# A two-layer trunk on one core: router stage by token tile, remainder passes moved last, first feed-forward splits reordered

## The chip, the cores and the metric

The kernel runs on one core of a Trainium2 chip. The metric is the device time of one execution in microseconds (us), as a median over runs. A profile is one further execution in which every instruction is recorded.

## What is computed

A trunk of two residual layers over 256 tokens of width 1024 (batch 1). Cut to what matters here:

```python
for l in range(2):
    h = rms_norm(x, norm_mix_g[l])
    # four token mixers of h (convolution, pooling, stick-breaking attention, retention), each gated:
    merged = sum(sigmoid(h @ w_gate[l, i]) * (y_i @ w_branch[l, i]) for i in range(4))
    x = x + merged @ w_out[l]                         # the merge
    x = x + cross_attention(rms_norm(x), rms_norm(mem), xa_wq, xa_wkv, ..., xa_wo)   # attention output: o @ xa_wo
    h = rms_norm(x, norm_ffn_g[l])
    if l == 0:
        g, u = split(h @ ffn_w_gu); x = x + (silu(g) * u) @ ffn_w_down     # D_FF = 2816
    else:
        logits = h @ moe_router                       # 8 experts
        top_val, top_idx = top_k(logits, 2); w = softmax(top_val)
        x = x + sum over experts e of combine[:, e] * swiglu(h, w_gu[e], w_down[e])
```

All inputs and outputs are float32.

## The kernel before, in words

**Precision.** A product of float32 operands is made of three passes of TensorE: each operand is split into a rounded part (`_hi`) and a remainder (`_lo`), and helper `product` (lines 587 to 589) issues hi x hi, lo x hi and hi x lo. So every weight tile and every turned activation is first rounded by ScalarE (`w_hi`, `hT_hi`, `oT_hi`) and its remainder is then made by VectorE (`w_lo`, `hT_lo`, `oT_lo`). In a product the token operand is the one written `hT`, `oT` or `eT`.

**Weights.** They stream from memory in tiles of 128x1024: SyncE loads `raw`, ScalarE writes `w_hi` (lines 1203 and 1221), VectorE writes `w_lo` (lines 1618 and 1630), TensorE waits for it with `have` or `e_have`. There are six slots in the dense part; the expert part has fourteen raw buffers and seven split slots. The order of the splits among the other work is written out by hand on ScalarE and VectorE (`split_to`, `ahead`, `e_split_to`).

**Tokens.** There are TT = 2 token tiles of 128. An activation of 128 tokens x 1024 is turned on TensorE (helper `turn`, line 624) into two halves of columns; banks 0 and 1 hold the columns 0 to 511 of both tiles, banks 2 and 3 the columns 512 to 1023.

**Order.** Each engine runs one list of instructions written out by hand, and semaphores link the lists. Nothing reorders at run time.

**Merge** (both layers): the sum `merged` is turned, rounded into `hT_hi` (ScalarE line 1395, semaphore `gT_hi`), its remainder goes into `hT_lo` (VectorE line 1906, `gT_lo`), and the output projection starts with `streamed`, which waits for both parts by `parts`.

**Attention output** (both layers): `on` is turned (line 944), `oT_hi` and `oT_lo` are made for each token tile (lines 1451 and 1969), and two column halves (nb) of two token tiles are projected and added to `xs` (VectorE line 1986).

**First feed-forward unit** (layer 0): the residual is turned and split in four banks; TensorE needs banks 0 to 3 in turn (c = 0 to 3).

**Router stage** (layer 1, between the attention output and the first expert): the second column half of `xs` is turned; ScalarE sums squares (line 1503) and writes the float32 turned copy `hT_f` (line 1494); TensorE makes 16 small products to logits (line 1033); VectorE scales `xn` (line 2023), copies the logits (line 2028) and picks two experts per token (lines 2036 to 2045); TensorE counts tokens per expert (lines 1039 to 1043); VectorE makes positions and `sel` (line 2062), and TensorE gathers the rows of expert 0 by products of `xn_hi` and `xn_lo` with `sel` (line 1059). Then the expert passes start. `xn_lo` of token tile 0 is made by GpSimd (line 548), of tile 1 by VectorE (line 2050). Helper `keep_warm` (line 637) issues matmuls of 512 columns whose results nobody reads: 5 before the second half of the logits, 13 behind them, 4 behind the counts.

## Time and profile before

| | |
|---|---|
| Median of 3 runs | 1503.1 us (1502.52 to 1503.16) |
| The profiled execution's own time | 1506.35 us |
| Its span (first to last instruction) | 1504.5 us |
| TensorE matmul busy | 1489.5 us, 99% |
| VectorE busy | 1173.0 us, 78% |
| ScalarE busy | 1007.5 us, 67% |
| GpSimd busy | 80.7 us, 5% |
| Data moved | 427.92 MB, mean 284 GB/s |

How to read it: a busy share says how long an engine had an instruction in flight. TensorE's is near the whole span, and that includes matmuls whose results are not read and matmuls at half clock. Its matmul records overlap (each is longer than the distance to the next), so the distance between two starts is the cost of one. Times of the timeline are counted from the span's start. PEclk is the granted clock of TensorE: 1.00 is 2.4 GHz, 0.50 is 1.2 GHz.

### The profile page before, as it was taken

The numbers are of one execution on the slowest core, as the hardware profiler recorded it, in microseconds if no ns is written. First come the engines' busy times: TensorE is split into PE (matmuls) and PEld (weight loads), VectorE is DVE, ScalarE is ACT, GpSimd is POOL, SyncE is SP. The second block draws the span as 40 slices with busy tenths as digits, with TensorE's granted clock in tenths as the row PEclk, the third lists the DMA queues.
The fourth block names the chain that finished last, engine by engine and source line by source line (L and its number), as shares of the span: only waits on it lengthen the run. The fifth ranks groups of instructions, "written<-read, shape, count | busy, mean of one in ns | idle before, by whom it ended". The sixth has DMA issues, their size and how long they took to land.

```text
span 1504.5 us, 22615 instructions
## 1 busy us (share of the span) xinstructions
PE 1489.5 (99%) x7129; PEld 1217.9 (81%) x7129; DVE 1173.0 (78%) x1412; ACT 1007.5 (67%) x1270; POOL 80.7 (5%) x97
## 2 busy tenths in 40 slices
PE   9999999999999999999999999999999999999998
PEld 7788878788887778878888888888888888888887
DVE  5578786655545588786698889888898888888888
ACT  6574566544436574657677777777787777877775
POOL 2000210111100000210020000000000000000010
PEclk9999999999999999999899999999999999999999
DMA  9445452898855445565499989999999899998994
GB/s 330 154 149 184 163 197 78 278 346 291 314 174 185 151 141 181 180 206 190 163 357 408 409 303 402 393 345 411 342 380 396 336 409 360 356 409 323 410 405 167
DMA packets 168481, 427.92 MB, mean 284 GB/s; under 512 B 17424, under 2 KB 46304, under 8 KB 168256
## 3 DMA queue, kind: packets, MB, share of 16 engines
q1 hardware_dynamic: 159744, 397.18, 72.3%
q0 software_dynamic: 8640, 29.63, 5.2%
q8 instruction: 39, 0.64, 0.2%
q14 instruction: 58, 0.48, 0.1%
HBM read 402.62 MB, written 24.12 MB: 284 GB/s over the span
## 4 chain that ended last, share of the span: by engine, by line
PE 96%; DVE 2%; ACT 2%; issue 0%; DVEq 0%; ACTq 0%
PE G L587 15%; PE G L589 15%; PE G L588 15%; PE A L589 14%; PE A L587 14%; PE A L588 14%; PE T L1091 1%; PE A L624 1%; PE T L587 1%; PE T L589 1%; PE T L588 1%; PE T L643 1%; PE T L637 1%; ACT hT_hi L1265 1%; PE G L937 0%; PE T L1049 0%
## 5 line engine op out<-in xcount | busy, mean ns | idle before, releaser
L1618 DVE TENSOR_TENSOR w_lo<-raw,w_hi 128x1024 fp32r<-128x1024 f32 x218 | 269.8, 1255 | 110.0 <-ACT w_hi L1203 109.4
L1203 ACT ACTIVATE w_hi<-raw 128x1024 fp32r<-128x1024 f32 x218 | 226.6, 1058 | 180.6 <-PE G L589 130.5
L1630 DVE TENSOR_TENSOR w_lo<-raw,w_hi 128x1024 fp32r<-128x1024 f32 (+1 forms) x240 | 265.6, 1155 | 18.0 <-ACT w_hi L1221 17.9
L1221 ACT ACTIVATE w_hi<-raw 128x1024 fp32r<-128x1024 f32 (+1 forms) x240 | 232.8, 1009 | 37.4 <-PE A L589 34.4
L587 PE MATMUL G<-w_hi,hT_hi 128*128 128x512 f32 (+1 forms) x616 | 243.7, 396 | 3.5 <-DVE hT_lo L1906 2.0
L589 PE MATMUL G<-w_lo,hT_hi 128*128 128x512 f32 (+1 forms) x616 | 239.8, 389 | 0.0
L588 PE MATMUL G<-w_hi,hT_lo 128*128 128x512 f32 (+1 forms) x616 | 239.4, 389 | 0.0
L1630 DVE TENSOR_TENSOR w_lo<-spare_m,w_hi 128x1024 fp32r<-128x1024 f32 (+1 forms) x160 | 181.6, 1151 | 0.9
L1221 ACT ACTIVATE w_hi<-spare_m 128x1024 fp32r<-128x1024 f32 (+1 forms) x160 | 156.7, 1004 | 11.3 <-PE A L589 10.8
L587 PE MATMUL A<-w_hi,eT_hi 128*128 128x512 f32 (+1 forms) x396 | 150.9, 381 | 0.0
L589 PE MATMUL A<-w_lo,eT_hi 128*128 128x512 f32 (+1 forms) x396 | 149.1, 376 | 0.0
L588 PE MATMUL A<-w_hi,eT_lo 128*128 128x512 f32 (+1 forms) x396 | 149.0, 376 | 0.0
L588 PE MATMUL G<-w_hi,eT_lo 128*128 128x512 f32 (+1 forms) x384 | 144.4, 376 | 0.0
L589 PE MATMUL G<-w_lo,eT_hi 128*128 128x512 f32 (+1 forms) x384 | 144.2, 376 | 0.0
L587 PE MATMUL G<-w_hi,eT_hi 128*128 128x512 f32 (+1 forms) x384 | 144.2, 375 | 0.0
L587 PEld LDWEIGHTS G<-w_hi,hT_hi 128*128 128x128 f32 x616 | 115.7, 188 | 32.5 <-issue 3.1
L589 PEld LDWEIGHTS G<-w_lo,hT_hi 128*128 128x128 f32 x616 | 115.7, 188 | 26.7
L588 PEld LDWEIGHTS G<-w_hi,hT_lo 128*128 128x128 f32 x616 | 115.7, 188 | 25.6 <-issue 0.5
L587 PE MATMUL A<-w_hi,e_aT_hi 128*128 128x512 f32 x340 | 134.8, 396 | 0.0
L589 PE MATMUL A<-w_lo,e_aT_hi 128*128 128x512 f32 x340 | 134.3, 395 | 0.0
L588 PE MATMUL A<-w_hi,e_aT_lo 128*128 128x512 f32 x340 | 134.3, 395 | 0.0
L1630 DVE TENSOR_TENSOR w_lo<-spare_h,w_hi 128x1024 fp32r<-128x1024 f32 (+1 forms) x80 | 91.3, 1165 | 8.4 <-ACT w_hi L1221 7.4
(416 smaller groups left out, 2363.9 us busy)
## 6 DMA issues: line engine op xcount, KB each, us to landing
raw<-in_moe_w_gu SPq DMA_DIRECT2D x114, 512.0 KB, 7.8
spare_m<-in_moe_w_gu SPq DMA_DIRECT2D x71, 512.0 KB, 8.1
raw<-in_moe_w_down SPq DMA_DIRECT2D x70, 512.0 KB, 8.4
raw<-in_w_gate SPq DMA_DIRECT2D x128, 256.0 KB, 3.1
spare_m<-in_moe_w_down SPq DMA_DIRECT2D x49, 512.0 KB, 8.1
raw<-in_ffn_w_gu SPq DMA_DIRECT2D x88, 256.0 KB, 4.4
raw<-in_moe_w_gu SPq DMA_DIRECT2D x56, 384.0 KB, 5.3
raw<-in_w_in SPq DMA_DIRECT2D x80, 256.0 KB, 4.4
```

Source lines behind the costliest of these rows:

```text
L587: pe.matmul(dst, a_hi, b_hi, start=first, stop=False)
L588: pe.matmul(dst, a_lo, b_hi, start=False, stop=False)
L589: return pe.matmul(dst, a_hi, b_lo, start=False, stop=last)
L624: mm = pe.transpose(TB[b][:, (kt % 2) * 256 + tt * P:(kt % 2) * 256 + tt * P + P], src[:, tt, kt * P:kt * P + P], ident)
L637: pe.matmul(bank[:], w_hi[2][:, 0:P], w_hi[2][:, 0:512], start=True, stop=True)
L643: mm = pe.transpose(dst[:, c * SEQ + tt * P:c * SEQ + tt * P + P], src(tt, slice(c * P, c * P + P)), ident)
L1091: mm = pe.transpose(T[c // 4][:, (c % 4) * P:(c % 4) * P + P], e_act[:, c * P:c * P + P], ident)
L1203: nc.scalar.activation(w_hi[slot(k)][:], buffer[:], ACT.Copy).then_inc(hi_ready, 1)
L1221: nc.scalar.activation(e_whi[j][:, 0:width], e_raw[e_raw_slot(m)][:, 0:width], ACT.Copy).then_inc(hi_ready, 1)
L1265: ins = nc.scalar.activation(dst[:, kt, :], bank, ACT.Copy, scale=gain[:, kt:kt + 1])
L1618: v.tensor_tensor(w_lo[slot(k)][:], buffer[:], w_hi[slot(k)][:].bitcast(F32), ALU.subtract).then_inc(lo_ready, 1)
L1630: v.tensor_tensor(e_wlo[j][:, cols], e_raw[e_raw_slot(m)][:, cols], e_whi[j][:, cols].bitcast(F32), ALU.subtract).then_inc(lo_ready, 1)
```

## The change

Five places change. (1) Merge, both layers: the first of four weight tiles is run with the eight passes of the rounded token part first, waiting only for `gT_hi`, and the four passes with the token remainder last, behind a wait for `gT_lo`. (2) Attention output, both layers, nb = 0: the same for each token tile, four passes and then two. (3) Layer 0, VectorE: of five weight splits ahead of the remainders of banks 2 and 3, three now stand behind them. (4) Router stage: the second column half is turned, squared and copied for one token tile at a time; of four expert weight splits on VectorE one stands now between each pair of residual adds, one behind them, and one behind the read of the number of items. (5) Five `keep_warm` matmuls ahead of the second logits are gone, 13 behind the logits are 7; both `xn_lo` are made on GpSimd; the remainder of the first gathered half stands ahead of the small products of the combine weights.

```diff
--- before.py
+++ after.py
@@ GpSimd @@
-            pool.wait_ge(S("xn_hi"), 1)
-            pool.tensor_tensor(xn_lo[:, 0, :], xn[:, 0, :], xn_hi[:, 0, :].bitcast(F32), ALU.subtract).then_inc(S("xn_lo0"), 1)
+            for tt in range(TT):
+                pool.wait_ge(S("xn_hi"), tt + 1)
+                pool.tensor_tensor(xn_lo[:, tt, :], xn[:, tt, :], xn_hi[:, tt, :].bitcast(F32), ALU.subtract).then_inc(S(f"xn_lo{tt}"), 1)
@@ TensorE: new helpers @@
+            def rounded_first(banks, n, hi, tiles, kks):
+                wh = w_hi[slot(n)][:].rearrange("p (k n) -> p k n", k=2)
+                wl = w_lo[slot(n)][:].rearrange("p (k n) -> p k n", k=2)
+                for tt in tiles:
+                    for k, kk in enumerate(kks):
+                        a = hi[:, kk, tt * P:tt * P + P]
+                        pe.matmul(banks[tt][:], a, wh[:, k, :], start=(kk == 0), stop=False)
+                        pe.matmul(banks[tt][:], a, wl[:, k, :], start=False, stop=False)
+
+            def remainders(banks, n, lo, tiles, kks, last):
+                wh = w_hi[slot(n)][:].rearrange("p (k n) -> p k n", k=2)
+                for tt in tiles:
+                    for k, kk in enumerate(kks):
+                        mm = pe.matmul(banks[tt][:], lo[:, kk, tt * P:tt * P + P], wh[:, k, :], start=False,
+                                       stop=last and kk == kks[-1])
+                return mm
@@ TensorE: streamed(..., late=None) @@
+                    if c == 0 and late:
+                        for tt in range(TT):
+                            pe.wait_ge(*free[tt])
+                        rounded_first(banks, n, hi, range(TT), (0, 1))
+                        pe.wait_ge(*late)
+                        remainders(banks, n, lo, range(TT), (0, 1), False).then_inc(used, 1)
+                        continue
@@ TensorE: merge @@
-                    parts("gT", 4 * l + c + 1)
+                    if c:
+                        parts("gT", 4 * l + c + 1)
+                    else:
+                        pe.wait_ge(S("gT_hi"), 4 * l + 1)
...
-                streamed(base + OUT0, hT_hi, hT_lo, [(S("prod"), done), (S("prod"), done)], second_merged)
+                streamed(base + OUT0, hT_hi, hT_lo, [(S("prod"), done), (S("prod"), done)], second_merged,
+                         late=(S("gT_lo"), 4 * l + 1))
@@ TensorE: attention output @@
-                            parts("oT", TT * l + tt + 1)
+                            pe.wait_ge(S("oT_hi"), TT * l + tt + 1)
+                            rounded_first(G, n, oT_hi, (tt,), range(KB))
+                            pe.wait_ge(S("oT_lo"), TT * l + tt + 1)
+                            mm = remainders(G, n, oT_lo, (tt,), range(KB), True)
+                            mm.then_inc(S("xproj") if tt == 0 else used, 1)
+                            continue
@@ TensorE: router @@
-            for half_k in range(2):
-                if half_k:
-                    pe.wait_ge(S("xo_added"), 4 * DEPTH)
-                    turn(xs, (2, 3), S("xT"))
-                if half_k:
-                    e_have(0, E_SKIP)
-                    keep_warm(T[0], 5)
-                pe.wait_ge(S("rhT"), 2 * half_k + 2)
-                for tt in range(TT):
-                    for k in range(4 * half_k, 4 * half_k + 4):
-                        mm = pe.matmul(G[tt][:, 0:NE], hT_f32[:, k, tt * P:tt * P + P], rt[:, k, :],
-                                       start=(k == 0), stop=(k == KT - 1))
+            def turn_late(tt):
+                pe.wait_ge(S("xo_added"), 4 * (DEPTH - 1) + 3 + tt)
+                for kt in range(4, KT):
+                    mm = pe.transpose(TB[2 + tt][:, (kt - 4) * P:(kt - 4) * P + P], xs[:, tt, kt * P:kt * P + P], ident)
+                mm.then_inc(S("xT"), 1)
+
+            def logits_of(tt, k0):
+                for k in range(k0, k0 + 4):
+                    mm = pe.matmul(G[tt][:, 0:NE], hT_f32[:, k, tt * P:tt * P + P], rt[:, k, :],
+                                   start=(k == 0), stop=(k == KT - 1))
+                return mm
+
+            turn_late(0)
+            pe.wait_ge(S("rhT"), 2)
+            logits_of(0, 0)
+            turn_late(1)
+            logits_of(1, 0)
+            for tt in range(TT):
+                pe.wait_ge(S("rhT"), 3 + tt)
+                mm = logits_of(tt, 4)
             mm.then_inc(S("logits"), 1)
-            keep_warm(T[0], 13)
+            e_have(0, E_SKIP)
+            keep_warm(T[0], 7)
             pe.wait_ge(S("picked"), 1)
@@ ScalarE: router @@
-            half_squares(0)
+            half_squares(0, 0)
+            half_squares(0, 1)
             whole_turned((0, 1))
-            half_squares(1)
+            half_squares(1, 0)
+            late_turned(0)
+            half_squares(1, 1)
             act_e.wait_ge(S("squares_added"), 1)
             token_root(DEPTH - 1, FFN)
-            whole_turned((2, 3))
+            late_turned(1)
@@ VectorE: attention output of both layers @@
-                            e_split_to(0, E_SKIP + 2 + 2 * tt)
+                            e_split_to(0, E_SKIP + 1 + tt)
...
                 if l:
+                    e_split_to(0, E_SKIP + 3)
                     break
+                split_to(FF_N0 + 5)
+                rest_wide(hT_lo, hT_hi, gains(l, G_FFN), S("hT_hi"), 12 * l + 8, S("hT_lo"), (2, 3))
                 ahead(base + XO0 + 2)
-                rest_wide(hT_lo, hT_hi, gains(l, G_FFN), S("hT_hi"), 12 * l + 8, S("hT_lo"), (2, 3))
@@ VectorE: router @@
-            dve.wait_ge(S("xn_hi"), 2)
-            v.tensor_tensor(xn_lo[:, 1, :], xn[:, 1, :], xn_hi[:, 1, :].bitcast(F32), ALU.subtract).then_inc(S("xn_lo1"), 1)
-
...
+            e_split_to(0, E_SKIP + 4)
+            rest_gathered(0, (0,))
             dve.wait_ge(S("gap_exp"), 1)
...
-            rest_gathered(0, (0,))
             e_split_to(0, E_SKIP + E_WRING - 1)
```

TensorE at the merge of layer 0, before (`cst,merged` is the turning of the merged sum, `G` the bank of the output projection):

```order
L624 MATMUL A<-cst,merged 128x128 x8
L587 MATMUL G<-w_hi,hT_hi 128x512
L588 MATMUL G<-w_hi,hT_lo 128x512
L589 MATMUL G<-w_lo,hT_hi 128x512
L587 MATMUL G<-w_hi,hT_hi 128x512
L588 MATMUL G<-w_hi,hT_lo 128x512
L589 MATMUL G<-w_lo,hT_hi 128x512
L587 MATMUL G<-w_hi,hT_hi 128x512
```

and now:

```order
L651 MATMUL A<-cst,merged 128x128 x8
L605 MATMUL G<-w_hi,hT_hi 128x512
L606 MATMUL G<-w_lo,hT_hi 128x512
L605 MATMUL G<-w_hi,hT_hi 128x512
L606 MATMUL G<-w_lo,hT_hi 128x512
L605 MATMUL G<-w_hi,hT_hi 128x512
L606 MATMUL G<-w_lo,hT_hi 128x512
L605 MATMUL G<-w_hi,hT_hi 128x512
L606 MATMUL G<-w_lo,hT_hi 128x512
L613 MATMUL G<-w_hi,hT_lo 128x512 x4
L651 MATMUL A<-cst,merged 128x128 x8
```

The `hT_lo` passes of the first tile stand behind all its `hT_hi` passes, ahead of the second turning.

VectorE in layer 0 from the last but one residual add of the attention output (`xs<-xs,T`) to the scale of the feed-forward norm (`rs`), before:

```order
L1986 TENSOR_TENSOR xs<-xs,T 128x512
L1665 SCALAR_TENSOR_TENSOR hT_lo<-A,gcol,hT_hi 128x256 x4
L1986 TENSOR_TENSOR xs<-xs,T 128x512
L1618 TENSOR_TENSOR w_lo<-raw,w_hi 128x1024 x5
L1665 SCALAR_TENSOR_TENSOR hT_lo<-A,gcol,hT_hi 128x256 x4
L1657 RECIPROCAL rs<-srt 128x2
```

and now:

```order
L2044 TENSOR_TENSOR xs<-xs,T 128x512
L1723 SCALAR_TENSOR_TENSOR hT_lo<-A,gcol,hT_hi 128x256 x4
L2044 TENSOR_TENSOR xs<-xs,T 128x512
L1676 TENSOR_TENSOR w_lo<-raw,w_hi 128x1024 x2
L1723 SCALAR_TENSOR_TENSOR hT_lo<-A,gcol,hT_hi 128x256 x4
L1676 TENSOR_TENSOR w_lo<-raw,w_hi 128x1024 x3
L1715 RECIPROCAL rs<-srt 128x2
```

The second `hT_lo` group stands behind two weight splits instead of five.

TensorE from the end of the attention output of layer 1 (`xs` is turned, `rt` is the router's weight, `lg` the picks), before:

```order
L1033 MATMUL G<-rt,hT_f 128x8 x8
L624 MATMUL A<-cst,xs 128x128 x8
L637 MATMUL T<-w_hi 128x512 x5
L1033 MATMUL G<-rt,hT_f 128x8 x8
L637 MATMUL T<-w_hi 128x512 x13
L1039 MATMUL T<-lg,cst 128x8
L1040 MATMUL T<-lg,cst 128x8
L1041 MATMUL T<-lg,cst 128x8
L1042 MATMUL G<-lg,cst 128x8
L1043 MATMUL G<-lg,cst 128x8
L637 MATMUL T<-w_hi 128x512 x4
```

and now:

```order
L1063 MATMUL A<-cst,xs 128x128 x4
L1069 MATMUL G<-rt,hT_f 128x8 x4
L1063 MATMUL A<-cst,xs 128x128 x4
L1069 MATMUL G<-rt,hT_f 128x8 x12
L664 MATMUL T<-w_hi 128x512 x7
L1086 MATMUL T<-lg,cst 128x8
L1087 MATMUL T<-lg,cst 128x8
L1088 MATMUL T<-lg,cst 128x8
L1089 MATMUL G<-lg,cst 128x8
L1090 MATMUL G<-lg,cst 128x8
L664 MATMUL T<-w_hi 128x512 x4
```

The turning is in two pieces of four, twelve of the sixteen logit products stand behind the second piece, and the unread `w_hi` matmuls are 7 and 4 instead of 5, 13 and 4.

## Rows read from the trace of the kernel before

**Rows 1.** The page, part 1: busy us (share of the span) xinstructions.
```profile
PE 1489.5 (99%) x7129; PEld 1217.9 (81%) x7129; DVE 1173.0 (78%) x1412; ACT 1007.5 (67%) x1270; POOL 80.7 (5%) x97
```

**Rows 2.** TensorE's waits: what waited, for whom: us in total, times, longest.
```profile
PE G L587 <- DVE hT_lo L1906: 2.0, 2, 1.0
...
PE A L587 <- issue: 1.1, 1, 1.1
...
PE A L1177 <- ACT ye_hi L1551: 0.6, 1, 0.6
PE G L587 <- DVE oT_lo L1969: 0.6, 2, 0.3
```

**Rows 3.** Timeline, merge of layer 0: start, us, engine, line, op, [idle before <-releaser].
```profile
202.84 0.47 PE L587 MATMUL G<-w_hi,hT_hi 128*128 128x512 f32 x1 [1.02 <-DVE hT_lo L1906]
...
202.05 1.29 DVE L1906 TENSOR_TENSOR hT_lo<-A,hT_hi 128x512 fp32r<-128x512 f32 x2 [0.23 <-ACT hT_hi L1395]
```

**Rows 4.** Timeline of TensorE, attention output of layer 0.
```profile
257.62 0.44 PE L944 MATMUL A<-cst,on 128*128 128x128 f32 x2 [0.29 <-DVE on L1965]
258.36 0.47 PE L587 MATMUL G<-w_hi,oT_hi 128*128 128x512 f32 x1 [0.29 <-DVE oT_lo L1969]
```

**Rows 5.** Timeline, first feed-forward unit: TensorE, then VectorE.
```profile
271.44 0.40 PE L589 MATMUL G<-w_lo,hT_hi 128*128 128x512 f32 x1
272.95 0.47 PE L587 MATMUL A<-w_hi,hT_hi 128*128 128x512 f32 x1 [1.11 <-issue]
...
266.31 5.76 DVE L1618 TENSOR_TENSOR w_lo<-raw,w_hi 128x1024 fp32r<-128x1024 f32 x5
271.99 1.65 DVE L1665 SCALAR_TENSOR_TENSOR hT_lo<-A,gcol,hT_hi 128x256 fp32r<-128x256 f32 x4
```

**Rows 6.** Timeline of ScalarE, router stage.
```profile
710.59 1.56 ACT L1494 ACTIVATE hT_f<-A,gcol 128x256 f32<-128x256 f32 x4
714.59 0.63 ACT L1503 ACTIVATE xn<-xs 128x512 f32<-128x512 f32 x1 [2.44 <-DVE xs L1986]
```

**Rows 7.** Timeline of VectorE, router stage.
```profile
713.88 0.68 DVE L1986 TENSOR_TENSOR xs<-xs,T 128x512 f32<-128x512 f32 x1
...
716.69 2.48 DVE L2023 SCALAR_TENSOR_TENSOR xn<-xs,rs,merged 128x1024 f32<-128x1024 f32 x2
721.97 0.24 DVE L2028 COPY lg<-G 128x8 f32<-128x8 f32 x2 [2.80 <-PE G L1033]
...
724.53 0.18 DVE L2045 TENSOR_TENSOR lg<-lg 128x16 f32<-128x16 f32 x1
```

**Rows 8.** Timeline of TensorE, router stage.
```profile
711.40 0.40 PE L589 MATMUL T<-w_lo,oT_hi 128*128 128x512 f32 x1
...
718.52 3.42 PE L1033 MATMUL G<-rt,hT_f 128*128 128x8 f32 x16
721.78 5.88 PE L637 MATMUL T<-w_hi 128*128 128x512 f32 x13
727.48 0.31 PE L1039 MATMUL T<-lg,cst 128*128 128x8 f32 x2
...
729.73 0.30 PE L1059 MATMUL T<-sel,xn_hi 128*128 128x128 f32 x1
...
733.33 0.45 PE L587 MATMUL A<-w_hi,eT_hi 128*128 128x512 f32 x1
```

**Rows 9.** Stretches: from:to, us, busy us (xinstructions) of each engine, PEclk, DMA share, GB/s.
```profile
712.00:727.50 15.50, 14.99 (x59) 13.15 (x60) 9.06 (x24) 8.73 (x16) 2.35 (x1) 0.56 0.36 127
727.50:729.70 2.20, 2.20 (x15) 1.68 (x13) 1.26 (x8) 0.00 (x0) 0.00 (x0) 1.00 0.00 0
```

**Rows 10.** GpSimd: its remainder, its merge adds (ns min/median/max), and VectorE beside them.
```profile
L548 POOL TENSOR_TENSOR xn_lo<-xn,xn_hi x1: 2349/2349/2349, 719.1 to 719.1; 128x1024 fp32r<-128x1024 f32 x1
...
L531 POOL TENSOR_TENSOR merged<-merged,gates x8: 1293/1302/2304, 191.8 to 643.6; 128x512 f32<-128x512 f32 x8
...
196.15 1.95 DVE L1618 TENSOR_TENSOR w_lo<-raw,w_hi 128x1024 fp32r<-128x1024 f32 x1
```

More of the change, by code:

```diff
@@ L595, in e_have, with streamed @@
                 pe.wait_ge(lo_ready, e_count(i, m))
-            def streamed(n0, hi, lo, free, before=None, banks=G, nchunks=4, kts=2, width=512):
+            def rounded_first(banks, n, hi, tiles, kks):
[13 more added lines that the diff above has]
+                return mm
+            def streamed(n0, hi, lo, free, before=None, banks=G, nchunks=4, kts=2, width=512, late=None):
                 for c in range(nchunks):
@@ L956, in _ @@
                         if nb == 0:
-                            parts("oT", TT * l + tt + 1)
+                            pe.wait_ge(S("oT_hi"), TT * l + tt + 1)
[4 more added lines that the diff above has]
+                            continue
                         for k in range(KB):
-                            mm = product((G, T)[nb][tt][:], oT_hi[:, k, tt * P:tt * P + P],
+                            mm = product(T[tt][:], oT_hi[:, k, tt * P:tt * P + P],
                                          oT_lo[:, k, tt * P:tt * P + P], wh[:, k, :], wl[:, k, :],
@@ L1496, in whole_turned, with half_squares, late_turned @@
                     ins.then_inc(S("rhT"), 1)
-            def half_squares(nb):
-                act_e.wait_ge(S("xo_added"), 4 * (DEPTH - 1) + 2 * nb + 2)
-                for tt in range(TT):
-                    sl = slice(nb * 512, nb * 512 + 512)
-                    nc.scalar.activation(xn[:, tt, sl], xs[:, tt, sl], ACT.Square,
-                                         accum_out=half_ssq[:, nb, tt:tt + 1]).then_inc(S("squares"), 1)
-            half_squares(0)
+            def half_squares(nb, tt):
+                act_e.wait_ge(S("xo_added"), 4 * (DEPTH - 1) + 2 * nb + tt + 1)
+                sl = slice(nb * 512, nb * 512 + 512)
+                nc.scalar.activation(xn[:, tt, sl], xs[:, tt, sl], ACT.Square,
+                                     accum_out=half_ssq[:, nb, tt:tt + 1]).then_inc(S("squares"), 1)
+            def late_turned(tt):
+                act_e.wait_ge(S("xT"), 12 * (DEPTH - 1) + 10 + tt + 1)
+                for kt in range(4, KT):
+                    g = G_FFN + KT * (DEPTH - 1) + kt
+                    ins = nc.scalar.activation(hT_f32[:, kt, tt * P:tt * P + P], TB[2 + tt][:, (kt - 4) * P:(kt - 4) * P + P],
+                                               ACT.Copy, scale=gcol[:, g:g + 1])
+                ins.then_inc(S("rhT"), 1)
+            half_squares(0, 0)
+            half_squares(0, 1)
             whole_turned((0, 1))
-            half_squares(1)
+            half_squares(1, 0)
+            late_turned(0)
+            half_squares(1, 1)
             act_e.wait_ge(S("squares_added"), 1)
             token_root(DEPTH - 1, FFN)
-            whole_turned((2, 3))
+            late_turned(1)
             for tt in range(TT):
```

## The prediction

> **What bounds the kernel now.** I read the page first. TensorE's matmuls fill 99% of the span, every other engine stays under 80% [rows 1], so a change counts only where it shortens TensorE's own list or a wait in it. The view of TensorE's waits comes next: the whole execution has under 12 us of them, and the change touches three: 2.0 us in two pieces for the merge's token remainder, 1.1 us once at the feed-forward start, 0.6 us in two pieces for the attention output's remainder [rows 2]. Behind the router the view has only one wait, 0.6 us at the very end [rows 2]: no weight tile and no load comes late there. A shift at the router therefore reaches the end whole. What no wait view shows is the router stage: TensorE reads as busy, yet 13 of its matmuls there feed nobody, and the granted clock averages 0.56 over 15.5 us [rows 8, 9]. The bulk of the answer lies there.
>
> **Merge, both layers.** The first pass stands only at 202.84, behind `hT_lo` and 1.02 us of idle; VectorE starts that remainder at 202.05, which is when the rounded part is ready [rows 3]. The new order lets eight passes start at about 202.10: 0.74 us gained. The four remainder passes come some 1.9 us later (eight passes at 0.23), when the remainder (ready by 202.7, half of the 1.29 us row) is long there. The number of passes is the same. Layer 1 waited the same 1.0 us [rows 2]. Two times 0.74 = 1.5 us.
>
> **Attention output.** In layer 0 the turning of tile 1 is issued at 257.62, two pieces 0.1 apart, and the first pass starts at 258.36 [rows 4]; with the rounded part alone it can start at 257.95: 0.4 us, between 0.3 (the idle shown) and 0.5. In layer 1 the same 0.4 is worth nothing by itself: ScalarE's list there, which I follow below from a time that does not move, takes it in.
>
> **First feed-forward unit.** TensorE starts a pass at 271.44, the next would stand at 271.67, and it stands at 272.95 [rows 5]. The cause is VectorE's order: five weight splits from 266.31, 1.14 us each, and only at 271.99 the remainder of bank 2 [rows 5]. With two splits ahead (free at 268.6) the remainder follows the rounded part at about 269.5 and ends before 270.3, so the wait goes entirely: 1.3 us. What is late next? The fourth weight tile's split ends near 272.4, and TensorE wants it at 274.5. Nothing. The loads behind the other two splits start up to 1.7 us later; their tiles are wanted more than 10 us later. Cost zero.
>
> The three together: 1.5 + 0.4 + 1.3 = 3.2 us.
>
> **Router stage, the chain.** Times are those of the old trace. ScalarE ends the first four turned copies at 712.15, bound by its own list [rows 6]. VectorE's last residual add stood at 713.88, behind two splits [rows 7]; with one split between it can follow TensorE's last pass at about 711.5, so ScalarE need not wait its 2.44 us [rows 6]. From 712.15: square sum of tile 0, 0.7; four copies of 128 columns, between 0.8 (half of the four copies' 1.56) and 1.56, I take 1.1 as the fixed part of an instruction does not halve; square sum of tile 1, 0.7; root and reciprocal, 0.8. That gives 715.5 for `xn`, where it stood at 716.69 [rows 7]. `xn` ends at 718.0 (2.48). The logits' second half starts in two pieces, at 714.0 and 716.35; eight products took 3.42 at the low clock [rows 8], so the last four end near 718.1. VectorE copies at 718.2 instead of 721.97. From that copy to the picks' end are 2.74 us (721.97 to 724.71 [rows 7]): picks at 720.95. TensorE's seven unread matmuls at 0.43 each (5.6 over 13 [rows 8]) run from 718.15 to 721.15. The counts start at 721.2 against 727.48: 6.3 us earlier. Of these, 3.8 are the shorter chain, and 2.5 the time in which the 13 unread matmuls ran on past the picks.
>
> **Router stage, the clock.** The counts at 727.48 met the full clock: it is granted from 727.5 [rows 9], after the 13 dense matmuls. Before, it had fallen to half among the small products behind the attention output's last pass at 711.40 [rows 8]. The new stage has no dense work from about 711.2 to 718.15, so it will fall too. Then seven matmuls, not 13, stand ahead of the counts. I take the clock still low there. Count pairs then cost 0.43 instead of 0.22 each; three feed VectorE (+0.6), and TensorE has five pairs and four unread matmuls, 2.15 + 1.7, until 725.1, which is later than the selection (721.2 + 2.25, the way from 727.48 to 729.73 [rows 8], + 0.6 = 724.1). The gather starts at 725.1 instead of 729.73: 4.6 us earlier. The gather takes 3.6 us at full clock (729.73 to 733.33 [rows 8]) and would take 7.2 at half. If the clock returns after about the 5.7 us of dense work that it took before (721.78 to 727.5), counted from 721.2 with the thin counts in it, that is near 727.5, 2.4 us into the gather: 1.2 us lost. Net 3.4 us.
>
> The Trainium skill ("TensorE: Matmul & The Clock Gate", part 1 on the HAM clock gate) says the same of the cause: the throttled state is the default and sustained activity releases it. The trace agrees at 727.5. By this rule alone fewer unread matmuls can leave the clock low for longer, which is rival 2.
>
> **Other edits.** GpSimd makes both `xn_lo`: 2.35 us each [rows 10]. `xn` of tile 0 is there at 716.7 (half of its 2.48), rounded by 717.9, so GpSimd works from 718.0 to 722.7, ahead of the gather. With VectorE at work beside it a GpSimd add went from 1.3 to 2.3 us and a weight split on VectorE from 1.22 to 1.95 [rows 10]; stretched alike, `xn_lo` would be done at 726.3 and hold the gather back 1.2 us. VectorE's work there is of 16 columns, so I take zero and keep 1.2 for the range. The fourth expert weight split moves behind the item count read; its tile is the fourth used, over 4 us after the gather, and the split takes 1.22. The small products of the combine weights have no reader before the last item. Both cost nothing. A load behind that split starts later too; the loads pause anyway there (DMA share 0.00 [rows 9]).
>
> The Trainium skill ("GPSIMD Engine Reference", key points) says that GpSimd shares its SBUF interfaces with VectorE and contends with instructions of two SBUF inputs. The trace shows that in the 1.95 us row. It speaks against moving work to GpSimd, by the 1.2 us just given.
>
> **Sum.** 3.2 + 3.4 = 6.6 us. The profiled execution would take 1506.35 - 6.6 = 1499.75. It lay 3.25 above the median of the runs, 1503.1, so the median is forecast at 1496.5 us.
>
> **Rivals.**
> 1. The clock returns with the seven matmuls and stays. For: 13 were enough with time to spare, and two thin products ahead do no harm. Against: the low stretch held through 5.7 us of such matmuls before. Then all 6.3 us stay: 3.2 + 6.3 = 9.5, 1493.6 us.
> 2. The clock stays low through the whole gather and about 4 us of the first expert passes. For: gather matmuls have 128 columns and a weight load each, half as dense as the 512-column ones that raised it. Against: the clock held at 1.00 through the gather before. Price: 4.6 - 3.6 - 2 = -1.0; 3.2 - 1.0 = 2.2, 1500.9 us.
> 3. Slower: the clock stays low far into the first expert item. Each microsecond at the low level costs half a microsecond. From rival 2's 2.2 us, a loss of 3 us needs 10.4 us more of it, some 14 us of expert passes at half clock; with 15 it is 1503.1 + 3.3 = 1506.4 us. Against: dense passes of 512 columns have always brought it back within 5.8 us.
> 4. The change does not do what it says ahead of the router: the waits at merge and feed-forward come back at the next hand-over (the next weight split, the next bank). Then 3.2 shrinks to about 0.5: 1499.2 us. Against: each next hand-over has over 0.7 us of slack as worked out.
>
> **Chances.** Forecast 0.42 (1494.8 to 1498.5), rival 1 0.25, rival 2 0.21, rival 4 0.07, rival 3 0.05. Within 0.2% (3 us) is about what a measurement of this kernel cannot tell from no change. Faster by more: the forecast, rivals 1 and 4 and half of rival 2, 0.81. Same: the rest of rival 2 and a little, 0.14. Slower 0.05. The range takes in rival 1 and its error below and rival 2 above: 1492.5 to 1501.3.
>
> **What would show it.** In the new profile: TensorE's 2.0 us and 1.1 us waits [rows 2] gone, the 0.6 at most one piece; first count matmul about 6 us closer to the attention output's last pass than the 16.1 us of before (711.40 to 727.48 [rows 8]); 'xn' on VectorE 1.2 us earlier in the stage; PEclk of the gather between 0.5 and 1. The forecast is wrong if the gather's clock is 1.00 throughout (rival 1), if it is 0.50 throughout (rival 2), if TensorE waits for `xn_lo`, or if a new wait of over 0.5 us stands at a weight split.

## The result: slower by 0.2%

| | before | changed |
|---|---|---|
| Median of 15 runs each, on the same chip | 1502.98 us (1502.46 to 1503.16) | 1506.01 us (1501.64 to 1506.19) |
| Ratio | | 1.0019, 95% interval 1.0012 to 1.0026 |
| The profiled execution's own time | 1506.35 us | 1506.01 us |
| Its span | 1504.5 us | 1504.3 us |

The forecast was 1496.5 us, with 1492.5 to 1501.3 as its range; the change costs 3.0 us instead of saving 6.6. The two profiled spans nearly agree, because the profiled execution of before lay 3.25 us above its own median and that of the changed kernel lies on its median. I come back to this below, as it is one of the causes. A difference of 3.0 us is also what the prediction called hardly to be told from no change; the interval lies above 1, so it is taken as real.

### Ahead of the router the change did what was forecast

TensorE in the changed kernel: merge of layer 0, attention output of layer 0, first feed-forward unit, last passes of the attention output of layer 1 (start, us, engine, line, operation, [idle before <- releaser]).

```profile
202.21 0.51 PE L605 MATMUL G<-w_hi,hT_hi 128*128 128x512 f32 x1 [0.25 <-ACT hT_hi L1442]
...
257.02 0.44 PE L975 MATMUL A<-cst,on 128*128 128x128 f32 x2 [0.29 <-DVE on L2023]
257.29 0.47 PE L605 MATMUL G<-w_hi,oT_hi 128*128 128x512 f32 x1
...
270.39 0.39 PE L590 MATMUL G<-w_lo,hT_hi 128*128 128x512 f32 x1
270.62 0.39 PE L588 MATMUL A<-w_hi,hT_hi 128*128 128x512 f32 x1
...
707.76 0.40 PE L590 MATMUL T<-w_lo,oT_hi 128*128 128x512 f32 x1
```

TensorE is idle for 0.25 us ahead of the merge's first pass where it was 1.02 [rows 3]: 0.77 us gained (forecast 0.74), and the same again in layer 1. From the second turning of `on` to the first pass are 0.27 instead of 0.74 us (257.62 to 258.36 [rows 4]): 0.47, forecast 0.4. The feed-forward's gap of 1.51 us between two passes [rows 5] is now 0.23: 1.28, forecast 1.3. The last pass of layer 1's attention output stands at 707.76 instead of 711.40 [rows 8]: 3.6 us earlier, forecast 3.2. The four gains just named add up to 3.3; the rest is about what the attention output of layer 1 can give, which I had counted at nothing and whose wait for `oT_lo` is gone as well.

### In the router stage all of it was lost, and more

TensorE's waits in the changed kernel (what waited, for whom: us in total, times, longest):

```profile
PE T L1086 <- DVE lg L2105: 4.5, 1, 4.5
...
PE A L1224 <- ACT ye_hi L1609: 0.6, 1, 0.6
```

Against [rows 2] the 2.0 and the 1.1 us are gone as forecast, 0.5 us for the merge's rounded part are left (two waits of 0.25), and a wait of 4.5 us stands there that before did not have: L1086 is the first count, L2105 the last step of VectorE's picks. Behind the router there is still only the 0.6 us wait for `ye_hi`.

VectorE, then GpSimd, in the router stage of the changed kernel:

```profile
712.00 2.48 DVE L2083 SCALAR_TENSOR_TENSOR xn<-xs,rs,merged 128x1024 f32<-128x1024 f32 x2
714.40 0.23 DVE L2088 COPY lg<-G 128x8 f32<-128x8 f32 x2
714.66 0.17 DVE L2096 TENSOR_REDUCE lg<-lg 128x2 f32<-128x16 f32 x1
714.87 1.99 DVE L2097 TENSOR_TENSOR lg<-lg 128x16 f32<-128x16 f32 x1
716.90 2.27 DVE L2098 TENSOR_TENSOR lg<-lg,cst 128x16 f32<-128x16 f32 x1
...
720.03 0.17 DVE L2097 TENSOR_TENSOR lg<-lg 128x16 f32<-128x16 f32 x1
```

```profile
714.46 4.67 POOL L549 TENSOR_TENSOR xn_lo<-xn,xn_hi 128x1024 fp32r<-128x1024 f32 x2 [63.30 <-ACT xn_hi L1572]
```

The chain came as worked out, or a little better: `xn` at 712.00 (715.5 - 3.2 = 712.3 was forecast), the copy of the logits at 714.40 (715.0). Then two operations of 128x16 take 1.99 and 2.27 us. The same two lines take 0.17 us each in the second round, from 720.03 on, when GpSimd is done. The first ends as GpSimd's first subtraction does (714.46 plus half of 4.67 is 716.8), the second as the second does (719.13). The reduction at 714.66 also has GpSimd at work beside it and is not slowed; it has one input. So 3.9 us go into the picks, and TensorE, whose seven unread matmuls are over at about 716.6, stands until 721.09.

TensorE from there on:

```profile
713.76 2.86 PE L664 MATMUL T<-w_hi 128*128 128x512 f32 x7
721.09 0.60 PE L1086 MATMUL T<-lg,cst 128*128 128x8 f32 x2 [4.46 <-DVE lg L2105]
...
725.10 0.31 PE L1106 MATMUL T<-sel,xn_hi 128*128 128x128 f32 x1
...
731.82 0.73 PE L588 MATMUL A<-w_hi,eT_hi 128*128 128x512 f32 x1
```

Stretches of the changed kernel (from:to, us, busy us (xinstructions) of PE, PEld, DVE, ACT, POOL, then the granted clock, the DMA share and GB/s):

```profile
715.00:718.00 3.00, 1.63 (x4) 0.71 (x3) 2.96 (x2) 1.85 (x2) 3.00 (x2) 0.50 0.00 0
718.00:721.00 3.00, 0.00 (x0) 0.00 (x0) 2.69 (x11) 0.00 (x0) 1.13 (x1) 0.50 0.00 0
...
730.00:733.00 3.00, 3.00 (x13) 2.81 (x13) 2.76 (x9) 0.94 (x2) 0.00 (x0) 0.50 0.00 0
733.00:736.00 3.00, 3.00 (x10) 2.37 (x10) 2.54 (x4) 1.67 (x2) 0.00 (x0) 0.70 0.79 239
```

The clock falls to its half level (1.2 of 2.4 GHz) at about 714.3, in the seven unread matmuls, and stays there through the idle, the counts, the whole gather (6.72 us where before it took 3.60 [rows 8]) and the first expert passes, until about 734.8. So there are two losses behind each other, VectorE's hold and the clock. The experiments take them apart, and first ask what before really does in this stage.

### The profile page after: what moved, and what is told of

Read it like the earlier page. It is cut to its first block, busy times and chain, and to the rows that moved or that the text cites. A ratio compares the mean times of both kernels' runs of the same rounds, so it can differ in the third digit from the quotient of the medians.

```text
span 1504.3 us, 22595 instructions
## 1 busy us (share of the span) xinstructions
PE 1487.9 (99%) x7118; PEld 1217.3 (81%) x7118; DVE 1176.2 (78%) x1411; ACT 1008.0 (67%) x1274; POOL 82.8 (6%) x98
## 4 chain that ended last, share of the span: by engine, by line
PE 95%; ACT 2%; DVE 2%; issue 0%; DVEq 0%; ACTq 0%
PE G L588 15%; PE G L589 15%; PE G L590 15%; PE A L590 14%; PE A L588 14%; PE A L589 14%; PE T L1138 1%; PE T L588 1%; PE T L590 1%; PE T L589 1%; PE A L651 1%; PE T L670 1%; ACT hT_hi L1312 1%; PE G L968 0%; PE T L1106 0%; PE T L1096 0%
## 5 line engine op out<-in xcount | busy, mean ns | idle before, releaser
L588 PE MATMUL G<-w_hi,hT_hi 128*128 128x512 f32 (+1 forms) x608 | 240.4, 395 | 1.4 <-DVE w_lo L1676 1.2
L590 PE MATMUL G<-w_lo,hT_hi 128*128 128x512 f32 (+1 forms) x608 | 236.4, 389 | 0.0
```

The costliest lines, as they stand in the source:

```text
L588: pe.matmul(dst, a_hi, b_hi, start=first, stop=False)
L590: return pe.matmul(dst, a_hi, b_lo, start=False, stop=last)
```

## The experiments

My theory A: GpSimd's subtraction of two SBUF operands holds VectorE's operations of two SBUF operands (A1), and the idle that this makes on TensorE keeps the clock low through the gather (A2). The rivals: the slow operations have another cause (C), the clock is low because of the narrow logits products and comes back at its own pace (D), or the gain ahead of the router never reached the end (B).

Each ratio below is against the kernel before, timed beside it on the same chip. The experiments were run in three sets, in which before had medians of 1503.05, 1502.66 and 1503.09 us. Where tenths matter, two kernels of different sets are compared by their distances from their own before.

### Before once more

No edit. 

> The kernel before once more, as a baseline with a profile of its own. The profile of before that the prediction read lies 3.25 us above the median of its timed runs (1506.35 against 1503.1). If that surplus is the clock in the router stage, a fresh profile that lies near 1503 shows the low clock ending earlier than 727.5 us, in the unread matmuls or in the counts, and the chain of VectorE and ScalarE at the same places as in the old one. If it is spread elsewhere, the first expert pass stands at 733.3 us again and the missing 3 us are in the expert part. Time by either: 1503.0, ratio 1.000.

Measured: 1503.07 us against 1503.05, ratio 0.9998 (0.9989 to 1.0008); the profiled execution 1503.2 us, its span 1501.4.

```profile
715.00:718.00 3.00, 3.00 (x12) 2.71 (x12) 1.47 (x3) 2.77 (x9) 0.00 (x0) 0.53 0.87 317
718.00:721.00 3.00, 3.00 (x23) 2.76 (x22) 2.08 (x6) 2.75 (x4) 1.68 (x1) 1.00 0.07 26
...
720.68 1.06 DVE L2037 TENSOR_TENSOR lg<-lg 128x16 f32<-128x16 f32 x1
...
719.32 2.38 POOL L548 TENSOR_TENSOR xn_lo<-xn,xn_hi 128x1024 fp32r<-128x1024 f32 x1 [64.83 <-ACT xn_hi L1514]
...
723.88 0.39 PE L1039 MATMUL T<-lg,cst 128*128 128x8 f32 x2 [0.62 <-DVE lg L2045]
...
730.20 0.45 PE L587 MATMUL A<-w_hi,eT_hi 128*128 128x512 f32 x1
```

Stretches, VectorE, GpSimd and TensorE of this run of before. In the usual execution the clock is back at about 717.8, in the five unread matmuls ahead of the logits' second half, not at 727.5 [rows 9]. The first expert pass stands at 730.20, not 733.33 [rows 8]: the 3.1 us are all in the router stage. The profile that the prediction read was of the rarer kind (5 of the 50 executions of before in the first two sets of runs took 1506.2 to 1506.4 us). Two more things could only be seen here. The picks and not the unread matmuls decide when TensorE counts (it waits 0.62 us), and before has a hold too: one 128x16 operation takes 1.06 us and ends at 721.74, GpSimd's subtraction at 721.70. The profile that the prediction read had no such hold: with the late clock the logits were copied only at 721.97 [rows 7], and GpSimd's subtraction (start 719.15) was over at 721.50.

### Only the edits ahead of the router

Against the changed kernel; the rest of the router stage (the turned copies, the squares, the expert splits and `xn_lo` of tile 1) goes back in the same way:

```diff
-            turn_late(0)
-            pe.wait_ge(S("rhT"), 2)
-            logits_of(0, 0)
-            turn_late(1)
...
+            for half_k in range(2):
+                if half_k:
+                    pe.wait_ge(S("xo_added"), 4 * DEPTH)
+                    turn(xs, (2, 3), S("xT"))
...
-            keep_warm(T[0], 7)
+            keep_warm(T[0], 13)
```

> Only the merge, attention output and feed-forward edits of the change; the router stage and what GpSimd does in it are those of before. Theory A (the edits ahead of the router pay as forecast, the loss is made in the router stage): the last pass of the attention output comes 3.2 to 3.6 us earlier and the end with it, 1499.4 to 1499.8 us, ratio 0.9978. Rival B (the router stage waits for a transfer or the clock, and what arrives earlier waits longer there): no change at the end, 1503.0, with the 3.4 us found again as idle or slow matmuls between 705 and 735 us.

Measured: 1499.52 us, ratio 0.9983 (0.9974 to 0.9992). That is 3.5 us less; its first expert pass stands at 726.56, 3.64 before that of the run above. The gain reaches the end whole; rival B is out. Four of the eleven executions took 1502.3 to 1502.7 us, at a mean granted clock of 0.995 instead of 0.998 or 0.999: the rarer kind of before is there in this kernel too.

### Only the router stage's edits

Against the changed kernel (the feed-forward's two splits go back too):

```diff
-                streamed(base + OUT0, hT_hi, hT_lo, [(S("prod"), done), (S("prod"), done)], second_merged,
-                         late=(S("gT_lo"), 4 * l + 1))
+                streamed(base + OUT0, hT_hi, hT_lo, [(S("prod"), done), (S("prod"), done)], second_merged)
...
-                            pe.wait_ge(S("oT_hi"), TT * l + tt + 1)
-                            rounded_first(G, n, oT_hi, (tt,), range(KB))
...
+                            parts("oT", TT * l + tt + 1)
```

> Only the router stage's edits (turns and scaling by token tile, 7 unread matmuls behind the logits, both xn_lo on GpSimd, the expert splits moved); merge, attention output and feed-forward as before. Theory A (two GpSimd subtractions hold VectorE's additions of two SBUF operands for 3.9 us, and the wait of TensorE behind them keeps the clock at 0.50 through the gather): slower than before by what the change costs plus the 3.4 us that it gains upstream, 1506.0 + 3.4 = 1509.4, at least 1506. Two VectorE operations of 128x16 take about 2 us each, TensorE waits 4.5 us ahead of the counts. Rival B (the router stage costs nothing and the upstream gain was never there at the end): 1503 to 1504.

Measured: 1508.77 us, ratio 1.0036 (1.0022 to 1.0050), 5.7 us more than before.

```profile
718.18 1.99 DVE L2061 TENSOR_TENSOR lg<-lg 128x16 f32<-128x16 f32 x1
720.20 2.26 DVE L2062 TENSOR_TENSOR lg<-lg,cst 128x16 f32<-128x16 f32 x1
...
724.39 0.59 PE L1051 MATMUL T<-lg,cst 128*128 128x8 f32 x2 [4.47 <-DVE lg L2069]
```

VectorE and TensorE of this kernel: the same two holds and the same wait. The two halves of the change are worth -3.5 and +5.7 us; their sum, +2.2, is 0.8 below the +3.0 measured for the whole. The two intervals, 1.4 and 2.1 us either way, do not resolve such a difference.

### GpSimd's second subtraction alone, in the kernel before

```diff
-            pool.wait_ge(S("xn_hi"), 1)
-            pool.tensor_tensor(xn_lo[:, 0, :], ...)
+            for tt in range(TT):
+                pool.wait_ge(S("xn_hi"), tt + 1)
+                pool.tensor_tensor(xn_lo[:, tt, :], ...)
...
-            v.tensor_tensor(xn_lo[:, 1, :], ...)          # VectorE, behind "gap"
```

> The kernel before with one edit: xn_lo of tile 1 is made by GpSimd behind tile 0's instead of by VectorE behind the picks. Nothing is moved on TensorE or ScalarE. In the fresh profile of before one 128x16 comparison of two SBUF operands takes 1.06 us instead of 0.18, and it ends where GpSimd's single subtraction does (about 721.8 us). Theory A (held until GpSimd's operation ends): with the second subtraction queued right behind the first, one more VectorE operation of two SBUF operands takes about 2.3 us, the picks end some 2.1 us later (about 725.9), TensorE waits 2.7 instead of 0.6 us ahead of the counts, and the time rises by 1 to 2 us, more if the clock falls in that wait (up to 3.6 us for a gather at half clock): 1504 to 1508. Rival B (GpSimd's work costs VectorE nothing, the slow operations of the changed kernel come from its earlier logits): 1503.0, since VectorE is relieved of 1.2 us ahead of the positions even 1502.

Measured: 1507.31 us (1503.61 to 1510.05, six runs), ratio 1.0034 (1.0021 to 1.0046). The profile is of the fastest of the six.

```profile
719.79 0.80 DVE L2038 TENSOR_TENSOR lg<-lg 128x16 f32<-128x16 f32 x1
720.63 2.31 DVE L2039 TENSOR_TENSOR lg<-lg,cst 128x16 f32<-128x16 f32 x1
...
718.20 4.70 POOL L549 TENSOR_TENSOR xn_lo<-xn,xn_hi 128x1024 fp32r<-128x1024 f32 x2 [64.81 <-ACT xn_hi L1515]
...
724.87 0.39 PE L1040 MATMUL T<-lg,cst 128*128 128x8 f32 x2 [1.21 <-DVE lg L2046]
```

VectorE, GpSimd and TensorE. The holds end at 720.6 and 722.9, with GpSimd's first subtraction (718.20 plus 2.35) and its second (722.90). This one edit, alone, makes the kernel before as slow as the changed kernel or slower, although it takes 1.2 us off VectorE. The 4.6 us of the median are more than the hold by itself. In the profiled execution, the fastest, TensorE's wait doubles to 1.21 us. The three executions of 1508.96 us and more have a mean granted clock of 0.994 or 0.995, the three others 0.998, so the clock has a part in the spread of 6.4 us; none of the longer ones has a trace that would show where.

### Tile 1 back on VectorE, in the changed kernel

```diff
-            for tt in range(TT):
-                pool.wait_ge(S("xn_hi"), tt + 1)
-                pool.tensor_tensor(xn_lo[:, tt, :], ...)
+            pool.wait_ge(S("xn_hi"), 1)
+            pool.tensor_tensor(xn_lo[:, 0, :], ...)
...
+            v.tensor_tensor(xn_lo[:, 1, :], ...)          # VectorE, behind "gap"
```

> The changed kernel with xn_lo of tile 1 on VectorE behind the gap, as before; tile 0 stays on GpSimd. Theory A: one GpSimd operation is left over the picks (714.5 to 716.8 us), so one of VectorE's 128x16 operations takes 2 us and the second is back at 0.18; picks end at about 719, TensorE waits about 2.3 instead of 4.5 us; the positions come behind the 1.2 us xn_lo: gather at about 722.5 and, with the clock at 0.50, about 2.3 us less than the changed kernel: 1503.5. Rival C (the order of VectorE's or TensorE's queue and not GpSimd makes them slow): both still take 2 us, 1506 or more.

Measured: 1502.69 us, ratio 1.0001 (0.9992 to 1.0010). One hold is left, and it ends with GpSimd's one subtraction (713.83 + 2.38 = 716.21):

```profile
714.24 2.00 DVE L2096 TENSOR_TENSOR lg<-lg 128x16 f32<-128x16 f32 x1
716.28 0.17 DVE L2097 TENSOR_TENSOR lg<-lg,cst 128x16 f32<-128x16 f32 x1
...
713.83 2.38 POOL L548 TENSOR_TENSOR xn_lo<-xn,xn_hi 128x1024 fp32r<-128x1024 f32 x1 [63.30 <-ACT xn_hi L1571]
```

In this profile (1503.85 us, above the median) TensorE's wait is 1.5 us (2.3 expected), and the gather is still at 0.50 throughout: 128x128 products of 415 ns each.

### Both on VectorE, in the changed kernel

```diff
-            for tt in range(TT):                          # GpSimd
-                pool.wait_ge(S("xn_hi"), tt + 1)
-                pool.tensor_tensor(xn_lo[:, tt, :], ...)
...
+            for tt in range(TT):                          # VectorE, behind "gap"
+                dve.wait_ge(S("xn_hi"), tt + 1)
+                v.tensor_tensor(xn_lo[:, tt, :], ...)
```

> The changed kernel with both xn_lo subtractions on VectorE, behind the gap and ahead of the positions; GpSimd has no arithmetic in the stage. Theory A1 (GpSimd's subtractions hold the picks): none of the 128x16 operations takes over 0.3 us, the picks end at about 717.1 us instead of 721.03, TensorE waits about 0.6 instead of 4.5 us. Then the two xn_lo of some 1.2 us each stand in front of the positions while TensorE counts; the gather starts at about 721.5 instead of 725.1: 3.6 us gained if the clock stays as it was for as many microseconds, 1502.4. Theory A2 (the idle of TensorE is also what keeps the clock low): with the wait gone the clock is back before or early in the gather, and up to 3.1 us more come back: 1499.3. Rival C (those VectorE operations are slow for another reason, such as their operands or the traffic of transfers): they still take 2 us each and the time stays at 1506.

Measured: 1502.01 us (1497.94 to 1502.79), ratio 0.9990 (0.9981 to 0.9999).

```profile
715.37 0.18 DVE L2094 TENSOR_TENSOR lg<-lg 128x16 f32<-128x16 f32 x1
715.58 0.17 DVE L2095 TENSOR_TENSOR lg<-lg,cst 128x16 f32<-128x16 f32 x1
...
721.55 0.45 PE L1103 MATMUL T<-sel,xn_hi 128*128 128x128 f32 x1 [1.39 <-DVE sel L2120]
...
718.00:721.00 3.00, 2.16 (x15) 1.64 (x13) 2.86 (x7) 2.04 (x3) 0.00 (x0) 0.99 0.00 0
721.00:724.00 3.00, 2.45 (x12) 2.48 (x12) 1.97 (x6) 0.00 (x0) 0.00 (x0) 0.58 0.02 5
724.00:727.00 3.00, 3.00 (x16) 3.00 (x15) 1.11 (x5) 0.60 (x1) 0.00 (x0) 0.50 0.59 168
```

VectorE, TensorE and stretches. A1 is shown: without arithmetic on GpSimd the two operations take 0.18 and 0.17 us, the picks are no longer waited for, and 4.0 us come back; C is out. But a second trough of the clock is there. It had returned at about 718.1; TensorE then ran out of work for 1.39 us ahead of the gather, as VectorE now makes both `xn_lo` before the positions, and from about 721.5 to 731.7 the clock is at 0.50 again. One of the eleven executions took 1497.94 us, at a mean granted clock of 0.997 where the others have 0.994 or 0.995.

### Only the fill, with VectorE's hold left in place

```diff
-            keep_warm(T[0], 7)
+            keep_warm(T[0], 17)
```

> The changed kernel with 17 unread matmuls behind the logits instead of 7, so that TensorE has work until the picks arrive at 721.0; VectorE's stall stays as it is. Theory A2 (the second half of the loss is the clock, and the idle before the picks keeps it low): the clock is back at 1.00 before the counts or in them, counts 1 us and gather 3.1 us shorter, expert passes up to 734.5 at full clock: 4.5 to 5.5 us less than the changed kernel, 1500.5 to 1501.5, where VectorE's held operations still take 2.0 and 2.3 us. Rival D (the clock is low because of the logits' narrow matmuls and comes back at its own pace, whatever TensorE does then): gather still at 0.50, 1506 or more.

Measured: 1499.18 us (1498.88 to 1504.29), ratio 0.9982 (0.9972 to 0.9992). That is 6.8 us less than the changed kernel by the medians, 6.5 by their distances from before (+3.0 and -3.5), by nothing but ten matmuls that nobody reads.

```profile
714.14 1.93 DVE L2097 TENSOR_TENSOR lg<-lg 128x16 f32<-128x16 f32 x1
716.10 2.30 DVE L2098 TENSOR_TENSOR lg<-lg,cst 128x16 f32<-128x16 f32 x1
...
713.48 6.79 PE L664 MATMUL T<-w_hi 128*128 128x512 f32 x17
722.67 0.30 PE L1106 MATMUL T<-sel,xn_hi 128*128 128x128 f32 x1
726.27 0.45 PE L588 MATMUL A<-w_hi,eT_hi 128*128 128x512 f32 x1
```

VectorE is held as in the changed kernel, but TensorE has work until the picks, the clock is back at 719.2, and the gather takes 3.60 us. D is out for this case: with the same logits products and nothing else changed, the clock comes back when TensorE is kept at work. It does so usually, not always: two of the eleven executions took 1504.1 and 1504.3 us, at a mean granted clock of 0.995 instead of 0.998. The gain was more than I had expected (4.5 to 5.5 us). It brings the kernel to where the edits ahead of the router are alone (both 3.5 us below before); as long as VectorE is held, the new order of the router stage is worth nothing.

### No arithmetic on GpSimd and both gaps filled

```diff
-            keep_warm(T[0], 7)
+            keep_warm(T[0], 13)
...
-            keep_warm(T[0], 4)
+            keep_warm(T[0], 8)
```

on top of the run with both on VectorE. 

> The changed kernel with both xn_lo on VectorE behind the gap (as in the run with both on VectorE, 1502.0 us) and with 13 unread matmuls behind the logits and 8 ahead of the gather instead of 7 and 4. In the run with 7 and 4, TensorE was idle for 1.4 us ahead of the gather, the clock fell to 0.50 at 721.3 and stayed there until 731.6, although it had been back at 718. Theory A2 (what is left there is the clock, set off by that idle): with the idle filled the clock stays up from 718 us on, the gather takes 3.6 instead of 6.7 us and the expert passes behind it run at full clock: about 4.5 us less, 1497.5, some 5.5 us below the kernel before and 2 below the run of the upstream edits alone. Rival E (the fill costs what it saves, or the clock falls all the same): 1501 to 1502.

Measured: 1497.51 us (1497.17 to 1498.61), ratio 0.9965 (0.9952 to 0.9978). This is the fastest kernel of the study, 5.2 us below before. TensorE has no idle from the last logits to the experts, the clock returns at 718.6 and stays, and the first expert pass stands at 725.42.

```profile
720.00:723.00 3.00, 3.00 (x20) 2.65 (x20) 1.86 (x9) 0.00 (x0) 0.00 (x0) 1.00 0.02 5
```

Against the run of the edits ahead of the router (3.5 us below before), the router stage's new order with the gaps filled is worth another 1.6 us.

### Which of the two fills

The same with 7 and 8 instead of 13 and 8. 

> Both xn_lo on VectorE, 7 unread matmuls behind the logits as in the changed kernel, 8 ahead of the gather instead of 4: between the run with 7 and 4 (1502.0) and the run with 13 and 8 (1497.5). Theory A2a (TensorE's idle just ahead of the gather is what drops the clock for it): with 8 the clock stays at 1.00 through the gather and nearly all comes back, 1497.5 to 1498.5. Rival A2b (the short fill behind the logits is what matters, since after 7 the clock is late to return): the gather is at 0.50 again, 1501.5 to 1502. Either way the low clock of some 6 us around the logits stays, since it starts before the unread matmuls do.

Measured: 1498.65 us (1497.21 to 1500.16), ratio 0.9966 (0.9955 to 0.9978).

```profile
720.00:723.00 3.00, 3.00 (x13) 2.52 (x12) 1.68 (x5) 0.00 (x0) 0.00 (x0) 0.58 0.03 5
```

In the profiled execution the clock returns late, at about 722.5, just inside the gather, which takes 3.74 us (722.07 to 725.81). By their distances from before (1.0 and 4.4 us) the four matmuls ahead of the gather are worth 3.4 us; the six behind the logits are not shown to be worth anything (ratios 0.9966 and 0.9965). A2b is out, as the gather is not at 0.50. A2a has the time right, but not the way: here the clock had not been back before the gather, so this run does not show that an idle makes it fall.

### One operand on GpSimd

```diff
-                pool.tensor_tensor(xn_lo[:, tt, :], xn[:, tt, :], xn_hi[:, tt, :].bitcast(F32), ALU.subtract).then_inc(...)
+                pool.tensor_scalar(xn_lo[:, tt, :], xn[:, tt, :], 0.0, None, ALU.mult).then_inc(...)
```

> The changed kernel with GpSimd's two subtractions (xn minus xn_hi, two SBUF operands of 128x1024) replaced by two multiplications of one operand of the same size; the remainders of xn that the gather reads are then zero. Theory A in its narrow form (it is GpSimd's second operand that holds VectorE's second operand): VectorE's 128x16 operations all take 0.18 us, TensorE's wait ahead of the counts falls from 4.5 to about 0.6 us, and the time to 1499 to 1502, by where the clock returns. Theory A in its wide form (any GpSimd arithmetic on SBUF holds VectorE's operations of two operands): two of them take as long as GpSimd's two operations, together some 2 to 5 us, and the time stays within 1503 to 1506.

Measured: 1501.86 us, ratio 0.9994 (0.9984 to 1.0003).

```profile
714.49 0.68 DVE L2097 TENSOR_TENSOR lg<-lg 128x16 f32<-128x16 f32 x1
715.20 0.17 DVE L2098 TENSOR_TENSOR lg<-lg,cst 128x16 f32<-128x16 f32 x1
...
716.87 1.07 DVE L2100 TENSOR_TENSOR lg<-lg 128x16 f32<-128x16 f32 x1
...
714.10 5.53 POOL L549 TENSOR_SCALAR xn_lo<-xn 128x1024 fp32r<-128x1024 f32 x2 [63.35 <-ACT xn_hi L1572]
```

VectorE, then GpSimd. Neither form of the theory is right as I wrote it. GpSimd's operation is longer now (2.77 us each), but the holds are shorter: they end 1.07 and 1.08 us after its two operations began (714.10 and 716.86), 1.4 us in all instead of 3.9. In between, 128x16 operations of two inputs run at 0.17 us with GpSimd at work. So this operation of one operand on GpSimd holds VectorE too, but only for about its first 1.1 us. The run changes the operation (a multiplication for a subtraction) together with the number of operands, so which of the two shortens the hold is not shown. TensorE's wait ahead of the counts is 1.37 us here; the clock, back at 716.5, is at 0.50 again from 719.9 to 730.2.

## Why the prediction was wrong

- **Merge, attention output, feed-forward**: right, 3.5 us at the end by the run of these edits alone, forecast 3.2. Rival 4 is out.
- **Router stage, the chain**: right up to the copy of the logits, which came at 714.40 where 715.0 was forecast. The 2.74 us from the copy to the end of the picks were read rightly, but in an execution in which GpSimd was done (721.50) before the picks began (721.97), so no hold is in them. In the fresh profile of before the same way takes 3.6 us, with one of 0.9.
- **Other edits, both `xn_lo` on GpSimd**: this step failed. It read the contention rows [rows 10], then took zero ("VectorE's work there is of 16 columns"), and kept 1.2 us for a late `xn_lo`. The price was sought on the wrong side, although the forecast's own times had GpSimd at work from 718.0 to 722.7 and the picks from 718.2 to 720.95. What a hold costs depends on how long GpSimd's operation is, not on how long VectorE's is: one 0.17 us operation took 1.99 and another 2.27 us. And it is paid not by the gather, but by the picks, which is TensorE's critical wait. `xn_lo` itself was ready at 719.13 and nobody waited for it. The Trainium skill ("SBUF — State Buffer", section "SBUF: two separate sides") says it as a rule: the port pair that VectorE and GpSimd share is an exclusive lock held for the whole instruction, and a VectorE instruction of two SBUF inputs is blocked by a GpSimd instruction that reads SBUF. For GpSimd's subtractions every trace here agrees, with about 0.05 us between GpSimd's end and VectorE's. For the operation of one operand the measurement differs, and decides: VectorE was let go 1.07 us into 2.77.
- **Router stage, the clock**: this step failed too. The forecast had seven unread matmuls end just when the picks do, and the clock back 2.4 us into the gather. With 4.5 us of idle instead, it stayed at 0.50 through counts, gather and 3.0 us of expert passes. That is what rival 2 described and priced at 4 us of passes. Its reason, that the gather's narrower matmuls do not bring the clock back, was not tested by itself, and fewer unread matmuls as such are only a part: with the same seven and no hold the clock was back at 718.1 in one profile (and fell again for the gather) and at 722.5 in another, with four more matmuls ahead of the gather.
- **The sum, its last line**: this failed too. It took 6.6 us from the profiled 1506.35 us and then another 3.25 for the distance to the median. The 3.25 were not overhead that every execution has. They were the low clock in the very stage that the change alters. A gain worked out against a stage with a late clock (the 2.5 us overrun of 13 unread matmuls, counts at 727.48) cannot be carried over to runs in which the clock is back at 717.8 and TensorE waits for the picks. Against the profile the forecast was 1499.75 us. That the changed kernel reaches 1499.2 with 17 unread matmuls is a coincidence: VectorE's hold is still in it, and the clock is not as forecast.

The trace of before already held a sign of how the two engines share. The prediction read the 1.95 us row [rows 10] as VectorE and GpSimd stretching each other. GpSimd's row beside it fits one waiting for the other better:

```profile
195.71 3.55 POOL L531 TENSOR_TENSOR merged<-merged,gates 128x512 f32<-128x512 f32 x2 [1.23 <-DVE gates L1850]
```

Its two adds took 1.31 and 2.30 us. The first was over at 197.0. VectorE's split, begun at 196.15, ended at 198.10, 1.1 us after that; alone it takes 1.22. The second add ended 1.2 us after the split; alone it takes 1.3.

The 9.5 us between 1496.5 and 1506.0 are then 3.25 for that last line and 6.3 in the profile. By the trace: the counts at 721.09 instead of 718.0 (721.2 - 3.2), 3.1; the gather 6.72 instead of 4.8 us, 1.9; half of the 3.0 us of expert passes at the low level, 1.5; together 6.5, and the span is 1504.3 instead of 1497.9. The experiments take off more than that, by another road: from 3.0 us above before to 1.0 below it with the subtractions off GpSimd, and to 5.2 below with the gaps filled as well. That last kernel is not the forecast one, since it has ten more unread matmuls and its clock is back before the gather.

What stays open is what decides the clock's return and fall. TensorE's wait of 1.21 us in the kernel before with GpSimd's second subtraction left the clock up, those of 1.39 us with both on VectorE and of 1.37 us with one operand on GpSimd were followed by its fall, and before itself gave an early and a late return in different executions. The runs show that filled gaps make the early return the usual case, not why the other occurs. The move of the fourth expert split was not tested by itself; no wait appeared at it.

## What to carry to other kernels

Before moving an operation of two SBUF operands to GpSimd, list the operations of two SBUF inputs that VectorE has in that time, and charge each with the rest of GpSimd's instruction, however short it is itself; if one lies on a chain that TensorE waits for, leave the work where it was. Where TensorE would run dry for a microsecond ahead of a dense stretch, compare the price of a few unread matmuls with that stretch at half clock: ten of them were worth 6.5 us here. And when the profiled execution is not at the median, find out where it differs before subtracting anything from either.

## What the runs showed of the hardware that I had not expected

- A subtraction of 128x1024 with two SBUF operands on GpSimd (2.35 us) holds a VectorE operation of two SBUF inputs until it ends, even one of 16 columns: 1.99 and 2.27 us instead of 0.17. A reduction of one input ran in 0.17 us beside it. With a multiplication of one operand on GpSimd the hold lasted 1.07 us of 2.77, in the one kernel that had it.
- The same program has its clock back at 717.8 us in one execution and at 727.5 us [rows 9] in another, 3.1 us apart at the end. When a change lies in such a stage, one profile is not enough.
- The clock can fall twice in one stage: back at 718.1 us, it was at half again from 721.5 to 731.7 us after 1.39 us without work. With one operand on GpSimd it did so again: back at 716.5, at half from 719.9 to 730.2, after 1.37 us without work.
